# Attention with plain 32-bit probabilities, values, keys and queries in place of split pairs

### What does this kernel compute?

```python
def softmax_attend(q, k, v):
    s = jnp.einsum('bqhd,bkhd->bhqk', q, k).astype(jnp.float32) * (MLA_QK_DIM ** -0.5)
    probs = jax.nn.softmax(s, axis=-1).astype(v.dtype)
    return jnp.einsum('bhqk,bkhd->bqhd', probs, v)
```

### What does the change do?

Queries, keys, values and transposed probabilities are kept once, as F32, and scores and value products are single plain F32 products. ScalarE and VectorE share the copies out of PSUM: of the two heads of a K step one each, of the V tiles every second one each, of a head's transposed probabilities the last 768 columns and the first 512. GpSimd's differences for the rotary part of the keys are gone. The steps' list is unchanged.

```diff
-        k_hi = put("k_hi", [P, 2, TOK], F32R, at=kb(11))
-        k_lo = put("k_lo", [P, 2, TOK], F32R)
-        v_parts = put("v_parts", [P, 2, TILES, BANK], F32R, at=kb(72))
+        k_f = put("k_f", [P, 2, TOK], F32, at=kb(11))
+        v_f = put("v_f", [P, TILES, BANK], F32, at=kb(92))
...
+        p_t = [put(f"p_t{i}", [P, TOK], F32, at=kb((120, 146)[i])) for i in range(2)]
...
@@ wide_claim, TensorE
             if n:
                 pe.wait_ge(wide_free[g], n)
+                kind, i = wide_names[2 * (n - 1) + g]
+                if kind == "t":
+                    pe.wait_ge(p_high, i + 1)
+                if kind == "K":
+                    pe.wait_ge(k_even, i + 1)
...
@@ s(h), TensorE
-                    last = split3(pe, acc[:, c, 0:w], (q_hi[0:QK, h], q_lo[0:QK, h]),
-                                  (k_hi[0:QK, h % 2, t0:t0 + w], k_lo[0:QK, h % 2, t0:t0 + w]), True, True)
+                    last = pe.matmul(acc[:, c, 0:w], q_f[0:QK, h], k_f[0:QK, h % 2, t0:t0 + w], start=True, stop=True)
...
@@ pv(h), TensorE
-                    both = acc[:, 0:2 * VD].rearrange("p (a v) -> p a v", v=VD)
-                    pe.matmul(both, p_hi[h % 2][:, k], v_parts[:, :, t, x], start=t == 0, stop=False)
-                    last = pe.matmul(acc[:, 0:VD], p_lo[h % 2][:, k], v_hi[:, t, x], start=False, stop=t == TILES - 1)
+                    if t == BANK // P:
+                        pe.wait_ge(p_high, h + 1)
+                    last = pe.matmul(acc[:, 0:VD], p_t[h % 2][:, t * P:(t + 1) * P], v_f[:, t, x], start=t == 0,
+                                     stop=t == TILES - 1)
...
@@ ScalarE: V, K, t
             def V(t):
-                src = full(act, ("V", t))
-                copy(v_hi[:, t], src).then_inc(v_hi_s, 1)
+                if t % 2 == 0:
+                    src = full(act, ("V", t))
+                    copy(v_f[:, t], src).then_inc(b_free(("V", t)), 1)
...
-                for hh in range(2):
-                    copy(k_hi[0:NOPE, hh], src[hh * NOPE:(hh + 1) * NOPE, 0:TOK]).then_inc(k_hi_s, 1)
+                copy(k_f[0:NOPE, 0], src[0:NOPE, 0:TOK]).then_inc(k_even, 1)
...
-                copy(p_hi[h % 2][:, :], src).then_inc(p_hi_s, 1)
+                copy(p_t[h % 2][:, BANK:], src).then_inc(p_high, 1)
...
@@ VectorE: V, K, t, pv
-                minus(v_lo[:, t], src, v_hi[:, t]).then_inc(b_free(("V", t)), 1)
+                if t % 2:
+                    src = full(dve, ("V", t))
+                    dve.tensor_copy(v_f[:, t], src).then_inc(b_free(("V", t)), 1)
...
-                for hh in range(2):
-                    dve.wait_ge(k_hi_s, 2 * pr + hh + 1)
-                    minus(k_lo[0:NOPE, hh], src[hh * NOPE:(hh + 1) * NOPE, 0:TOK], k_hi[0:NOPE, hh])\
-                        .then_inc(w_free(("K", pr)) if hh else k_lo_s, 1)
+                if pr:
+                    wide_done(dve, ("s", 2 * pr - 1))
+                dve.tensor_copy(k_f[0:NOPE, 1], src[NOPE:2 * NOPE, 0:TOK]).then_inc(w_free(("K", pr)), 1)
...
-                dve.wait_ge(p_hi_s, h + 1)
-                minus(p_lo[h % 2][:, :], src, p_hi[h % 2][:, :]).then_inc(w_free(("t", h)), 1)
+                dve.tensor_copy(p_t[h % 2][:, 0:BANK], src).then_inc(w_free(("t", h)), 1)
...
-                link(dve, "dve", dve.tensor_scalar(mix[:, x], src[:, 0:VD], stat("sum", h), None, ALU.mult))
-                dve.scalar_tensor_tensor(out=mix[:, x], in0=src[:, VD:2 * VD], scalar=stat("sum", h), in1=mix[:, x],
-                                         op0=ALU.mult, op1=ALU.add).then_inc(b_free(("pv", h)), 1)
+                dve.tensor_scalar(mix[:, x], src[:, 0:VD], stat("sum", h), None, ALU.mult)\
+                    .then_inc(b_free(("pv", h)), 1)
...
```

More of the change, by code:

```diff
@@ L229, in build @@
         mask_raw = put("mask_raw", [P, LEVELS, P], F32, at=kb(173))
-        k_hi = put("k_hi", [P, 2, TOK], F32R, at=kb(11))
-        k_lo = put("k_lo", [P, 2, TOK], F32R)
-        v_parts = put("v_parts", [P, 2, TILES, BANK], F32R, at=kb(72))
-        v_hi, v_lo = v_parts[:, 0], v_parts[:, 1]
+        k_f = put("k_f", [P, 2, TOK], F32, at=kb(11))
+        v_f = put("v_f", [P, TILES, BANK], F32, at=kb(92))
         kv_sq = put("kv_sq", [P, TOK], F32, at=kb(72))
         kv_r = put("kv_r", [P, TOK], F32)
[L237 to L240, removed]
+        p_t = [put(f"p_t{i}", [P, TOK], F32, at=kb((120, 146)[i])) for i in range(2)]
         probs = put("probs", [P, 2, TOK], F32, at=kb(130))
@@ L1554, in build @@
                 turn((kind, i, 1), 7)
-        wide, wide_turns = 0, {}
+        wide, wide_turns, wide_names = 0, {}, []
         for kind, i in STEPS:
@@ L1559, in build @@
                 wide_turns[kind, i] = (wide % 2, wide // 2)
+                wide_names.append((kind, i))
                 wide += 1
@@ L1630, in build @@
                              "wkv_lo_s", "qn_hi_s", "qn_lo_s"))
-        q_raw, q_hi_s, q_lo_s, rot_hi, rot_lo, v_hi_s, k_hi_s, k_lo_s, s_max, p_hi_s, m_hi_s, m_lo_s = (
-            sem(n) for n in ("q_raw", "q_hi_s", "q_lo_s", "rot_hi", "rot_lo", "v_hi_s", "k_hi_s", "k_lo_s", "s_max",
-                             "p_hi_s", "m_hi_s", "m_lo_s"))
+        q_raw, rotated_s, k_even, s_max, p_high, m_hi_s, m_lo_s = (
+            sem(n) for n in ("q_raw", "rotated", "k_even", "s_max", "p_high", "m_hi_s", "m_lo_s"))
         wo_in, wo_hi_s, wo_lo_s, wo_mm = (sem(f"wo_{n}") for n in ("in", "hi", "lo", "mm"))
@@ L1979, in s @@
                 acc = wide_claim(pe, ("s", h))
-                pe.wait_ge(q_lo_s, 1)
-                pe.wait_ge(rot_lo, 2)
+                wide_freed(pe, ("q", 0))
+                pe.wait_ge(rotated_s, 2)
                 if h % 2:
@@ L1984, in s @@
                 else:
-                    pe.wait_ge(k_lo_s, h // 2 + 1)
+                    pe.wait_ge(k_even, h // 2 + 1)
                 for c, (t0, w, _) in enumerate(CHUNKS):
-                    last = split3(pe, acc[:, c, 0:w], (q_hi[0:QK, h], q_lo[0:QK, h]),
-                                  (k_hi[0:QK, h % 2, t0:t0 + w], k_lo[0:QK, h % 2, t0:t0 + w]), True, True)
+                    last = pe.matmul(acc[:, c, 0:w], q_f[0:QK, h], k_f[0:QK, h % 2, t0:t0 + w], start=True, stop=True)
                 last.then_inc(w_full(("s", h)), 1)
@@ L2005, in pv @@
                 for t in range(TILES):
-                    k = slice(t * P, (t + 1) * P)
-                    both = acc[:, 0:2 * VD].rearrange("p (a v) -> p a v", v=VD)
-                    pe.matmul(both, p_hi[h % 2][:, k], v_parts[:, :, t, x], start=t == 0, stop=False)
-                    last = pe.matmul(acc[:, 0:VD], p_lo[h % 2][:, k], v_hi[:, t, x], start=False, stop=t == TILES - 1)
+                    if t == BANK // P:
+                        pe.wait_ge(p_high, h + 1)
+                    last = pe.matmul(acc[:, 0:VD], p_t[h % 2][:, t * P:(t + 1) * P], v_f[:, t, x], start=t == 0,
+                                     stop=t == TILES - 1)
                 last.then_inc(b_full(("pv", h)), 1)
@@ L2268, in q @@
                 copy(flat(q_f[0:NOPE]), src[0:NOPE]).then_inc(q_raw, 1)
-                wide_freed(act, ("q", 0))
-                copy(q_hi[0:QK], q_f[0:QK]).then_inc(q_hi_s, 1)
             def rot(_):
@@ L2275, in rot @@
                 for slot in range(2):
-                    copy(k_hi[NOPE:QK, slot], side[NOPE:QK, :]).then_inc(rot_hi, 1)
+                    copy(k_f[NOPE:QK, slot], side[NOPE:QK, :]).then_inc(rotated_s, 1)
             def V(t):
-                src = full(act, ("V", t))
-                copy(v_hi[:, t], src).then_inc(v_hi_s, 1)
+                if t % 2 == 0:
+                    src = full(act, ("V", t))
+                    copy(v_f[:, t], src).then_inc(b_free(("V", t)), 1)
             def K(pr):
@@ L2285, in K @@
                     wide_done(act, ("s", 2 * pr - 2))
-                    wide_done(act, ("s", 2 * pr - 1))
-                for hh in range(2):
-                    copy(k_hi[0:NOPE, hh], src[hh * NOPE:(hh + 1) * NOPE, 0:TOK]).then_inc(k_hi_s, 1)
+                copy(k_f[0:NOPE, 0], src[0:NOPE, 0:TOK]).then_inc(k_even, 1)
             def exp(h):
@@ L2298, in t_ @@
             def t_(h):
-                src = wide_done(act, ("t", h))[:, 0:TOK]
+                src = wide_done(act, ("t", h))[:, BANK:TOK]
                 if h >= 2:
                     full(act, ("pv", h - 2))
-                copy(p_hi[h % 2][:, :], src).then_inc(p_hi_s, 1)
+                copy(p_t[h % 2][:, BANK:], src).then_inc(p_high, 1)
             def o(_):
@@ L2657, in q @@
                 dve.tensor_tensor(q_f[r], q_f[r], src[r], ALU.add).then_inc(w_free(("q", 0)), 1)
-                dve.wait_ge(q_hi_s, 1)
-                minus(q_lo[0:QK], q_f[0:QK], q_hi[0:QK]).then_inc(q_lo_s, 1)
             def V(t):
-                src = full(dve, ("V", t))
-                dve.wait_ge(v_hi_s, t + 1)
-                minus(v_lo[:, t], src, v_hi[:, t]).then_inc(b_free(("V", t)), 1)
+                if t % 2:
+                    src = full(dve, ("V", t))
```

(15 more changed lines are left out.)

### Where does the old version spend its time?

One profiled execution on the slowest core, in us unless ns is written; L12 is line 12 of the kernel. 1 busy time (PEld: TensorE's weight loads), 2 busy tenths in 40 slices (PEclk: granted clock), 3 DMA queues, 4 the chain that ended last, 5 costly groups with the idle time before them and its releaser, 6 DMA issues. The chain is left out here.

```text
span 1372.8 us, 17428 instructions; the slowest of 8 cores (1361.3 to 1372.8 us)
## 1 busy us (share of the span) xinstructions
PE 1274.8 (93%) x6452; PEld 1059.2 (77%) x6452; DVE 942.0 (69%) x1382; ACT 564.2 (41%) x864; POOL 251.5 (18%) x360
## 2 busy tenths in 40 slices
PE   7799799999999999999999999999899987886996
PEld 2378688878888888888888887996787876785885
DVE  2867688778798798797565758877723437456884
ACT  3463222222322322323654543645623345446673
POOL 0034333334434333442000200000021010000000
PEclk9899999999999999999999999999999978876998
DMA  8534766676675676665997755765300000327791
GB/s 269 170 85 112 211 216 213 215 212 198 219 241 180 215 241 175 214 215 184 299 284 235 238 172 166 241 213 167 101 9 0 16 0 1 123 93 276 260 353 46
DMA packets 93366, 242.94 MB, mean 177 GB/s; under 512 B 11361, under 2 KB 25057, under 8 KB 90337
## 3 DMA queue, kind: packets, MB, share of 16 engines
q1 hardware_dynamic: 85538, 218.75, 49.7%
q0 software_dynamic: 7744, 23.08, 5.8%
HBM read 203.77 MB, written 38.01 MB: 176 GB/s over the span
## 5 line engine op out<-in xcount | busy, mean ns | idle before, releaser
L61 PE MATMUL bank<-b_hi,s_hi 128*128 128x512 f32 x624 | 248.9, 399 | 10.6 <-DVE s_lo L730 6.7
L62 PE MATMUL bank<-b_lo,s_hi 128*128 128x512 f32 x624 | 244.5, 392 | 0.0
L63 PE MATMUL bank<-b_hi,s_lo 128*128 128x512 f32 x624 | 243.6, 390 | 0.0
L61 PEld LDWEIGHTS bank<-b_hi,s_hi 128*128 128x128 f32 x624 | 118.0, 189 | 37.1 <-DVE s_lo L730 7.6
L63 PEld LDWEIGHTS bank<-b_hi,s_lo 128*128 128x128 f32 x624 | 117.9, 189 | 24.9
L62 PEld LDWEIGHTS bank<-b_lo,s_hi 128*128 128x128 f32 x624 | 118.1, 189 | 24.2 <-issue 1.7
L369 DVE CUSTOM_DVE_ANT_0 ada_w<-ada_w,cond_context 128x1024 f32<-128x1024 f32 x80 | 98.1, 1227 | 44.1 <-DMA ada_w<-in_w_ada 43.8
L61 PE MATMUL bank<-yu_hi,yw_hi 128*128 128x512 f32 x308 | 120.5, 391 | 4.2 <-DVE yw_lo L1283 2.2
L63 PE MATMUL bank<-yu_hi,yw_lo 128*128 128x512 f32 x308 | 119.9, 389 | 0.0
L62 PE MATMUL bank<-yu_lo,yw_hi 128*128 128x512 f32 x308 | 119.9, 389 | 0.0
L61 PE MATMUL bank<-bc_hi,s_hi 128*128 128x256 f32 x352 | 101.5, 288 | 13.2 <-DVE v L1012 8.8
(11 more groups left out here) (361 smaller groups left out, 2972.1 us busy)
## 6 DMA issues: line engine op xcount, KB each, us to landing
ada_w<-in_w_ada SPq DMA_DIRECT2D x80, 512.0 KB, 4.5
w_raw<-in_f_in SPq DMA_DIRECT2D x44, 512.0 KB, 6.3
g_raw<-in_f_in SPq DMA_DIRECT2D x11, 2048.0 KB, 14.7
yu_raw<-u_op SPq DMA_DIRECT2D x77, 256.0 KB, 4.5
w2s<-in_f_out POOLq DMA_DIRECT2D x88, 128.0 KB, 4.0
w_s<-w2s POOLq DMA_DIRECT2D x44, 256.0 KB, 4.0
u_op<-v SPq DMA_DIRECT2D x44, 256.0 KB, 5.1
yw_raw<-w_s SPq DMA_DIRECT2D x44, 256.0 KB, 3.7
```

The lines of the kernel that those rows point to most:

```text
L61: pe.matmul(acc, w[0], x[0], start=start, stop=False)
L62: pe.matmul(acc, w[0], x[1], start=False, stop=False)
L63: return pe.matmul(acc, w[1], x[0], start=False, stop=stop)
```

### How long did it take before?

| | before |
|---|---|
| median of the runs | 1374.18 us |
| span of the profiled execution, slowest core | 1372.8 us (cores 1361.3 to 1372.8) |
| PE busy | 1274.8 us (93%) |
| DVE busy | 942.0 us (69%) |
| ACT busy | 564.2 us (41%) |
| POOL busy | 251.5 us (18%) |
| mean granted clock of the cores | 0.959 to 0.964 |

### What was predicted before the run?

It took the attention stretch to be bound by TensorE's products and its waits for a chain between engines. Removing 4 + 9 + 4, about 17 us, and adding 4 us nets about 13 us less: 1362 us, range 1350 to 1370 us.

### Faster or slower?

New time over old: 0.9916, so faster.

| | before | after |
|---|---|---|
| median of the runs | 1374.49 us | 1363.68 us |
| ratio after to before, 95% interval | | 0.9916 [0.9896, 0.9936] |
| span of the profiled execution, slowest core | 1372.8 us | 1362.1 us |
| attention stretch, median of the 8 cores | 116.6 us (114.9 to 118.9) | 103.2 us (99.5 to 105.0) |
| its first part (queries, K and V steps, up to the GLA mix) | 48.3 us | 39.5 us |

What follows compares the result with a forecast made beforehand.

Steps and rivals of the forecast that it cites:

- a chain between the engines: Attention stretch: TensorE busy 15 to 16 us of each 20, otherwise waiting for alternating engines; copies and its product times count.
- The price of the plain score products: Scores of 1280 columns: from about 1.8 to 2.2 us per head at full clock; 4 us added over 8 heads.
- the value products would stay level: Value product: from 20 short products to 10 plain ones of 64 columns, level or slightly shorter.
- The keys' copies: After K steps: the next head's exponential starts about 1.2 us earlier in three head pairs; 4 us removed.
- The copies of the transposed probabilities: Each head: freed nearly 2 us sooner, estimated as 1 us on average over 8 heads, all at the last; 9 us removed.
- The V copies: Ten V steps: they lose their second pass, some 4 us of it exposed.
- A lower granted clock: TensorE: some of the net 13 us may be lost, as a TensorE waiting more often is granted less; no separate size.
- The way to a slower kernel: Attention stretch: copies mostly hidden, half-clock plain products cost 1 us per head for scores, as much for values; 1380 us; slower 0.06.

### Why was the prediction right?

The main cause of the measured outcome is the chain of copies out of PSUM that TensorE waits for: with every copy made serially on ScalarE and then VectorE, and the plain 32-bit products kept, the kernel took 1.0022 of the time of the kernel before, against 0.9916 with the shared copies, so the copies are worth 14.6 us and the new product form nothing but a cost. With the shared copies and products of the old form and number it took 0.9869. In the attention stretch the serial copies cost 14.5 us: 7.9 us more waiting of TensorE, and 6.6 us in which the same products were busy longer, at a lower granted clock (0.75 against 0.83 in the first part). So about half of the effect is the wait itself.

Point by point:

- That TensorE in the attention stretch waits for a chain between the engines in which the copies count, beside its own product times, was right. TensorE's idle time in the stretch fell from 18.8 to 10.2 us as a median of the cores, and the stretch from 116.6 to 103.2 us.
- The price of the plain score products was put at 4 us over 8 heads. With the old product forms beside the shared copies the stretch was 3.5 us shorter and the kernel 6.5 us (give or take 4). The size holds. At full clock a score step went from 1.82 us (1176.96 to 1178.78 us of the trace before) to 2.15 us. The Trainium skill, page "FP8 and Floating Point Precision", section "TensorE Precision Notes", says that true FP32 takes four passes through the array; an estimate from it, taking a pass as one column a cycle at 2.4 GHz, is 2.13 us for 1280 columns. The trace agrees with 2.15 us.
- That the value products would stay level was right: ten tiles took 2.26 us before (1174.70 to 1176.96) and 2.28 us after (1156.34 to 1158.62, core 6), 20 short products or 10 plain ones, which the trace shows as 20 records.
- The keys' copies were priced at 4 us, from ScalarE's one copy less ahead of the exponential. Put in series again alone they cost 8.8 us of the stretch, 5.3 us of it waiting; TensorE's wait for the exponential rose from 1.7 to 4.5 us on core 6, so that part of the step was right. What was left out is VectorE's side: its two differences of 1.49 us stood between the products of K and the next even head's scores (with the serial copies TensorE waited 2.0 us there), and ahead of the V tile whose bank the GLA output product takes over, where TensorE waited 3.64 us before the change and 1.7 us with the keys alone in series.
- The copies of the transposed probabilities were priced at 9 us, 1 us a head and more. This is the step that failed, the estimate that nearly 2 us saved per head would show as 1 us: in series again alone they cost 3.2 us of the stretch and 3.4 us (give or take 4) of the kernel, and TensorE waited only 0.3 us more. The rest is busy time at a lower clock; in the second part of the stretch, the heads, cores with a clock of 0.97 to 0.98 took 58.9 to 59.0 us with either way of copying. The trace before could have told it: among TensorE's waits none names `p_lo`. While the difference ran, TensorE had other work: in one head before the change it ran from 1175.88 to 1177.37 us, and TensorE was busy with the value product of another head and the next scores until 1178.78 us.
- The V copies were priced at 4 us. In series again alone they cost 3.4 us in their own part, 2.2 us of it waiting, but 1.3 us of the stretch and 1.0 us (give or take 4) of the kernel.
- A lower granted clock was named as a possible loss. It rose: from 0.74 to 0.79 in the first part to 0.81 to 0.84, and from 0.80 to 0.83 in the second to 0.87 to 0.97. Of the 13.4 us of the stretch, 8.6 are idle time and 4.8 are busy time that became shorter, although the products became longer; I put that second piece down to the clock.
- The way to a slower kernel (copies mostly hidden, plain products at half clock in most of the stretch, 1 us a head each for scores and values) doesn't add up to its 1380 us: 16 us more are 1390 us, unless 10 us of exposed copies are taken off, which it doesn't say. Nor was the clock halved for most of the time: granted clocks of 0.74 to 0.83 before the change make it, by an estimate from the two levels of 1.2 and 2.4 GHz, a third to a half.

The three copies, one at a time, cost 8.8 + 3.2 + 1.3 = 13.3 us of the stretch against 14.5 for all together, so the 17 us forecast for them were a little high; less 4 us for the products they gave 13 us where 10.8 were measured. That the total came out near owes something to errors of opposite sign, and so to luck: 5 us too little for the keys, 6 too much for the probabilities, 3 too much for the V steps. In TensorE's waits alone keys, probabilities and V copies gave 5.3, 0.3 and 1.6 us, 7.2 together against 7.9 for all at once. Two kernels with high and low parts agree: with keys and queries split TensorE waited 5.2 us more than in the changed kernel, with values and probabilities split 2.2 us more.

What stays open: whether the clock follows from the shorter waits. In the first part the two go together in direction (waits of 7.7 to 8.1 us: 0.74 to 0.79; of 5.1 us or less: 0.78 to 0.85). In the second they don't: with waits of 8.6 to 8.9 us on every core the changed kernel ran at 0.87 on four cores, 0.92 on one and 0.97 on three, and with serial copies, waiting about 10 us, six of eight cores had 0.87. No run changed the clock and nothing else, so the part of the gain that is shorter busy time isn't shown to belong to one copy or another.

### What carries over to other kernels?

Where a stage alternates between TensorE and two engines that empty its banks, count for each bank the passes between "product done" and "bank free", and let two engines take half each rather than one after the other; here that bought more than the longer products cost. Before pricing a shorter copy, look for it among the waits of the engine that matters: the probabilities' copies, which no wait named, were worth at most a third of the 9 us that their durations suggested. And price both engines of a two-engine hand-over, not only the one whose successor is seen. Where the clock differs between cores of one execution, compare waits, or cores at the same clock, before a difference of a few microseconds is put down to an edit.

### What did the runs show of the hardware?

- Cores that ran the same code with equal waits differed by 5.4 us of 103, and by their granted clock. After the change cores 2, 4 and 7 needed 99.5 us for the stretch and cores 0, 1, 3 and 6 104.9 to 105.0, with idle times within 0.3 us of each other. The scores of head 3 on core 2 and on core 6:

```profile
1155.56 2.37 PE L1987 MATMUL bank<-k_f,q_f 96*128 96x512 f32 x6
```

```profile
1158.62 4.06 PE L1987 MATMUL bank<-k_f,q_f 96*128 96x512 f32 x6
```

  2.37 us at 2.4 GHz (granted clock 1.00 over it), 4.06 us mostly at 1.2 GHz (0.58). The Trainium skill, page "TensorE: Matmul & The Clock Gate", section "What's actually happening", says that "the default state is throttled, and activity releases the throttle"; the first part agrees in direction (wait 7.8 us at 0.79 before, 1.4 us at 0.84 after on core 6), and the second part shows cores with equal waits at different clocks.
- VectorE's plain copy out of PSUM costs as much as its subtraction of two operands: 1490 ns for 1280 columns in either form (transposed probabilities), 692 and 689 ns for 512 (values). The gain of one copy over high and low parts is that there is one pass less, not that the pass is cheaper.
- A value product of 64 plain columns takes 0.23 us, although a plain product of 256 columns takes 0.44 and a quarter of that is 0.11 us; it is as long as the two fp32r products that it replaced. Both forms load weights twice per tile (160 loads for 80 tiles, before and after, on core 1), which may set the pace; no run isolated it.
